# Conv chunk 0 interleaved with pool front 0, and the order of the weight stream changed

## The chip, the cores and the metric

The kernel runs on all 8 cores of one Trainium2 chip. Each core takes one prompt sequence of 2,048 tokens and 16 of the 128 short sample sequences (16 x 8 = 128 tokens), so 2,176 tokens in 17 tiles of 128, and every core runs the same program on its own tokens with the whole set of weights. The metric is the device time of the slowest core, in microseconds (us).

## What is computed

One layer of a decoder whose mixer has two branches on the same normalised input. Both take their input from one projection `w_in`, whose 4,096 columns are 512 for the pool branch (`u`), 512 each for `bg`, `cg`, `hv` of the conv branch, and 1,024 each for the two merge gates.

```
hn = rmsnorm(x, g_mix)
z = hn @ w_in                       # u | bg | cg | hv | gp | gc
pool_out, _ = pool_branch(u, ...)   # windows 2/4/8/16 over four groups of 128 channels,
                                    # mean minus the token itself, a 128x128 map per group, a scale
conv_out, _ = conv_branch(bg, cg, hv, ...)   # v = cg * hv; y = w0*v[t-2] + w1*v[t-1] + w2*v[t]; bg * y
merged = sigmoid(gp) * (pool_out @ w_pool_up) + sigmoid(gc) * (conv_out @ w_conv_out)
x = x + merged @ w_o
# then a SwiGLU feed-forward and a gated per-layer embedding, both behind a norm of their own
```

## The kernel before

One Python function writes, for each engine, the list of its instructions; the engine works its list strictly in the order in which it was written, and an instruction waits on semaphores for the ones that it depends on (`Em.op`, line 93 in every row of the profile; `Em.dma`, line 121). So the order of the calls in `build_nc` is the order of the work on every engine, and what is written later on one engine stands behind what is written earlier.

The stages around the change:

- **Norm of the input** (`s1_step`, `norm_front`, `norm_back`). A tile of x (128 tokens) is loaded on SP's queue into one of four buffers. ScalarE squares it and takes the root of the mean, VectorE takes the reciprocal (`reciprocal`) and, in the kernel before, scales the tile to bf16 (`tensor_scalar`); TensorE transposes it in eight pieces, and VectorE evicts the result, times `g_mix`, into `hnT`. A step writes the front of tile k-1 ahead of the back of tile k-2, so VectorE's list has reciprocal and scale of the next tile ahead of the eviction of this one. `norm_front` can scale on ScalarE too (`scale_eng="act"`); the last norm of the feed-forward does.
- **Pool front** (`s2_front(g)`, g = 0 to 3). Per block of tokens (four of 512, one of 128) eight matmuls with one weight of `w_in`, and ScalarE evicts them to a buffer of f32, `ubuf[g % 2]`; a few short matmuls for history and states follow. Front 0 calls `before_tb` ahead of each block, which writes the norm of the block's tiles.
- **Pool back** (`s2_back_pool(g)`, `s2_back_d(g)`) on GpSimd: g+1 passes of window sums over that buffer and a difference to `dbuf[g % 2]`. Then **`s2_gmm(g)`**: one matmul per block with the group's 128x128 map, evicted by ScalarE.
- **Conv chunk** (`s3_chunk(cc)`, cc = 0 to 3), one for each 128 channels, with three weights. Per block: three groups of eight matmuls, in the order C, H, B, each into its own PSUM bank. ScalarE evicts C (`csb`); VectorE multiplies H by it into V (`vbuf`); ScalarE makes the first tap from V; VectorE adds the second and third tap (`scalar_tensor_tensor`) and multiplies by B. A tail of 32 short matmuls gives the conv state.
- **Merge** (`s4_chunk(m)`, m = 0 to 7) with four weights each (gate, gate, `w_pool_up`, `w_conv_out`), and ScalarE's sigmoids.

PSUM has eight banks, and `nb()` hands them out in turn. Weights come as a stream: the list `WL` has them in the order of their use, `load_w()` takes the next, and `w_issue()` writes the loads on GpSimd's queue, at most eight ahead (`NSLOT`) of the count of finished ones, which `w_done` raises. Since the load stands in GpSimd's list, it stands behind the pool passes written ahead of it, and its own wait (the slot's last matmul) holds up the passes written behind it.

In the kernel before the stages are called like this (lines 655 to 661 and 731 to 742, the state outputs left out):

```
    s2_front(0, before_tb=lambda tb: s1_upto(tiles_of(tb)[-1]))
    s2_front(1)
    s2_back_pool(0); s2_back_d(0)
    s2_front(2)
    s2_back_pool(1); s2_back_d(1)
    s2_gmm(0)
    s2_back_pool(2); s2_back_d(2)
    s3_chunk(0)
    s2_front(3)
    s2_gmm(1)
    s2_back_pool(3); s2_back_d(3)
    s3_chunk(1); s2_gmm(2); s3_chunk(2); s2_gmm(3); s3_chunk(3)
```

Of the kernel before, what the change touches and what calls it, by code (L numbers as in the profile page):

```python
# [169 lines left out]
def build_nc():  # L170
# [55 lines left out]
    NSLOT = 8  # L226
# [59 lines left out]
    xin1 = []  # L286
# [95 lines left out]
    def nb():  # L382
        b = bankc[0] % 8
        bankc[0] += 1
        return b
# [10 lines left out]
    def wl_s3(cc):  # L396
        WL.append((wcol(w_in, 512 + cc * 128), 8))
        WL.append((wcol(w_in, 1024 + cc * 128), 8))
        WL.append((wcol(w_in, 1536 + cc * 128), 8))
    for g in range(3):  # L400
        WL.append((wcol(w_in, g * 128), 8))
    wl_s3(0)
    WL.append((wcol(w_in, 3 * 128), 8))
    for cc in range(1, 4):
        wl_s3(cc)
    for m_ in range(8):
        WL.append((wcol(w_in, 2048 + m_ * 128), 8))
        WL.append((wcol(w_in, 3072 + m_ * 128), 8))
# [7 lines left out]
    def w_issue():  # L416
        while wst["issued"] < len(WL) and wst["issued"] < wst["done"] + NSLOT:
# [2 lines left out]
            em.dma("pool", wslot[j % NSLOT][:, 0:kn, :], src_ap, Dw[j % NSLOT], writes=[Rw[j % NSLOT]])  # L420
            wst["issued"] += 1

    def load_w():
        j = wst["taken"]
        wst["taken"] += 1
        assert j < wst["issued"], (j, wst)
        return j % NSLOT

    def w_done(n):
        wst["done"] += n  # L430
        w_issue()

    def tiles_of(tb):
# [108 lines left out]
    def s1_step():  # L542
        k = s1k[0]
        s1k[0] += 1
        for kk in ([0, 1, 2] if k == 0 else [k + 2]):
            if kk < NT:
                em.dma("sp", xin1[kk % NX1][:, :], xtile(kk), Dxin1[kk % NX1], writes=[Rxin1[kk % NX1]])
        if 0 <= k - 1 < NT:
            i = (k - 1) % 2
            ix = (k - 1) % NX1  # L550
            norm_front(xin1[ix][:, :], Rxin1[ix], xn1[i], Rxn1[i])
        if 0 <= k - 2 < NT:
            i = (k - 2) % 2
            norm_back(xn1[i], Rxn1[i], 0, k - 2)
# [8 lines left out]
    def vs_view(buf):  # L563
        return buf[:, 2 + SEQ:LV].rearrange("p (s r) -> p s r", r=10)

    def s2_front(g, before_tb=None):
        ui = g % 2
        U = ubuf[ui]
        slot = load_w()
        for tb in range(5):  # L570
            if before_tb is not None:
                before_tb(tb)
            n = NB[tb]
            b = nb()
            mm_fm(b, n, slot, 8, lambda k, tb=tb, n=n: hnT[:, k, CB[tb]:CB[tb] + n], [Rh[t] for t in tiles_of(tb)])
            if tb < 4:
                em.op("act", "activation", dict(out=U[:, 15 + CB[tb]:15 + CB[tb] + 512], in_=psum[:, b, :], func=AF.Copy),
                      reads=[Rps[b]], writes=[Ru[ui]])
            else:
                em.op("act", "activation", dict(out=us_view(U)[:, :, 15:23],  # L580
                                                in_=psum[:, b, 0:128].rearrange("p (s j) -> p s j", j=8), func=AF.Copy),
                      reads=[Rps[b]], writes=[Ru[ui]])
        b = nb()
        for hh in range(2):
            em.op("pe", "transpose", dict(out=psum[:, b, hh * 120:(hh + 1) * 120],
                                          in_=stp[hh][0:120, g * 128:(g + 1) * 128], identity=identf[0:120, 0:120]),
                  reads=[Rconst, Ridentf], writes=[Rps[b]], sig=(hh == 1))
        em.op("act", "activation", dict(out=us_view(U)[:, :, 0:15],
                                        in_=psum[:, b, 0:240].rearrange("p (s r) -> p s r", r=15), func=AF.Copy),
              reads=[Rps[b]], writes=[Ru[ui]])  # L590
        b = nb()
        for j, t in enumerate([15, 16]):
            for k in range(8):
                em.op("pe", "matmul", dict(out=psum[:, b, j * 128:(j + 1) * 128], lhsT=hnT[:, k, t * 128:(t + 1) * 128],
                                           rhs=wslot[slot][:, k, :], start=(k == 0), stop=(k == 7)),
                      reads=[Rw[slot], Rh[t]], writes=[Rps[b]], sig=(k == 7 and j == 1))
        em.op("act", "activation", dict(out=ustage[:, :, g * 128:(g + 1) * 128],
                                        in_=psum[:, b, 0:256].rearrange("p (j c) -> p j c", j=2), func=AF.Copy),
              reads=[Rps[b]], writes=[Rust])
        w_done(1)  # L600

    Rhd_p = Res()

# [48 lines left out]
                                            scale=pscale[:, g:g + 1]),  # L652
                  reads=[Rps[b], Rconst], writes=[Rpo[g][tb]])

    s2_front(0, before_tb=lambda tb: s1_upto(tiles_of(tb)[-1]))
    s2_front(1)
    s2_back_pool(0); s2_back_d(0)
    s2_front(2)
    s2_back_pool(1); s2_back_d(1)
    s2_gmm(0)  # L660
    s2_back_pool(2); s2_back_d(2)

    csc = [0]

    def s3_chunk(cc):
        vi = cc % 2
        V = vbuf[vi]
        sl_b = load_w(); sl_c = load_w(); sl_h = load_w()
# [4 lines left out]
                                        in_=psum[:, b, 0:32].rearrange("p (s r) -> p s r", r=2), func=AF.Copy),  # L673
              reads=[Rps[b]], writes=[Rvpre[vi]])
        for tb in range(5):
            n = NB[tb]
            hres = [Rh[t] for t in tiles_of(tb)]
            rhs = lambda k, tb=tb, n=n: hnT[:, k, CB[tb]:CB[tb] + n]
# [39 lines left out]
        for j, t in enumerate([15, 16]):  # L718
            for wi_, sl in enumerate([sl_c, sl_h]):
# [6 lines left out]
        em.op("act", "activation", dict(out=ctm[:, :, :], in_=pv[:, :, 0, :], func=AF.Copy), reads=[Rps[b]], writes=[Rctm])  # L726
        em.op("dve", "tensor_tensor", dict(out=vstage[:, :, cc * 128:(cc + 1) * 128], in0=pv[:, :, 1, :], in1=ctm[:, :, :], op=ALU.mult),
              reads=[Rps[b], Rctm], writes=[Rvst])
        w_done(3)

    s3_chunk(0)
    s2_front(3)
    em.dma("sp", npp[:, :], ustage[113:128, 0, :], Dust, reads=[Rust], final=True)
    for s in range(16):
        em.dma("sp", nps[s, 7:15, :], ustage[s * 8:(s + 1) * 8, 1, :], Dust, reads=[Rust], final=True)
    s2_gmm(1)
    s2_back_pool(3); s2_back_d(3)
    s3_chunk(1)
    s2_gmm(2)
    s3_chunk(2)  # L740
    s2_gmm(3)
    s3_chunk(3)
    em.dma("sp", ncp[:, :], vstage[126:128, 0, :], Dvst, reads=[Rvst], final=True)
    for s in range(16):
        em.dma("sp", ncs[s, :, :], vstage[s * 8 + 6:s * 8 + 8, 1, :], Dvst, reads=[Rvst], final=True)
# [10 lines left out]
    def s4_chunk(m):  # L756
        sl_gp = load_w(); sl_gc = load_w(); sl_pu = load_w(); sl_co = load_w()
        for tb in range(5):
# [17 lines left out]
                  reads=[Rps[b4], Rs4[q + 1]], writes=[Rs4[q + 3]])  # L776
            em.op("pool", "tensor_tensor", dict(out=merged[:, m, c0:c0 + n], in0=t1[:, 0:n], in1=t2[:, 0:n], op=ALU.add),
                  reads=[Rs4[q + 2], Rs4[q + 3]], writes=[Rm[m][tb]])
        w_done(4)

    for m in range(8):
        s4_chunk(m)
# [42 lines left out]
    def s6_in(part, f0, nf, fl):  # L825
        wi = part % 2
        f = f0 + fl
        sl_g = load_w(); sl_u = load_w()
        if fl == 0:
            em.dma("pool", wfo[wi][:, 0:nf, :],  # L830
                   w_ffn_out[f0 * 128:(f0 + nf) * 128, :].rearrange("(f p) n -> p f n", p=128),
                   Dwfo[wi], writes=[Rwfo[wi]])
            if part == 4:
                em.dma("pool", wpg_sb[:, :, :], w_ple_gate.rearrange("(k p) n -> p k n", p=128), Dwpg, writes=[Rwpg])
                em.dma("pool", wple_sb[:, :, :], w_ple.rearrange("(k p) n -> p k n", p=128), Dwple, writes=[Rwple])
                em.dma("sp", gfin[:, :], g_final.partition_broadcast(128), Dgfin, writes=[Rgfin])
        for tb in range(5):
            n = NB[tb]
            c0 = CB[tb]
            hres = [Rh[t] for t in tiles_of(tb)]  # L840
            bg = nb(); mm_fm(bg, n, sl_g, 8, lambda k, c0=c0, n=n: hnT[:, k, c0:c0 + n], hres)
            bu = nb(); mm_fm(bu, n, sl_u, 8, lambda k, c0=c0, n=n: hnT[:, k, c0:c0 + n], hres)
            si = sgc6[0] % 2
            sgc6[0] += 1
            em.op("act", "activation", dict(out=sg6[si][:, 0:n], in_=psum[:, bg, 0:n], func=AF.Silu),
                  reads=[Rps[bg]], writes=[Rsg6[si]])
            em.op("dve", "tensor_tensor", dict(out=act_sb[:, fl, c0:c0 + n], in0=psum[:, bu, 0:n], in1=sg6[si][:, 0:n], op=ALU.mult),
                  reads=[Rps[bu], Rsg6[si]], writes=[Ract[fl][tb]])
        w_done(2)

    def s6_out(part, nf, t):
        wi = part % 2
# [148 lines left out]
```

How the kernel before makes its waits and increments, by code:

```python
        def thunk(eng, waits=waits, fn=fn, sig=sig, s=s):  # L102
            for (ws, wv) in waits:
                eng.wait_ge(ws.h, wv)
            ins = fn(eng)
            if sig:
                ins.then_inc(s.h, 1)
# [10 lines left out]
        def thunk(eng, waits=waits, out=out, in_=in_, kw=kw, dsem=dsem):  # L118
            for (ws, wv) in waits:
                eng.wait_ge(ws.h, wv)
            eng.dma_start(out=out, in_=in_, **kw).then_inc(dsem.h, 16)
# [12 lines left out]
        def thunk(eng):  # L134
            for (s, v) in lst:
                eng.wait_ge(s.h, v)
```

## Time and profile before

| what | value |
|---|---|
| time, median of 2 runs (lowest, highest) | 1123.68 us (1122.15, 1125.22) |
| the profiled execution's own time | 1122.99 us |
| its span on the slowest core (all cores) | 1121.4 us (1117.0 to 1121.4) |
| mean granted clock, slowest core (all cores) | 0.960 (0.960 to 0.971) |
| TensorE busy | 981.2 us, 87% of the span |
| VectorE, ScalarE, GpSimd busy | 483.4, 301.4, 279.1 us |
| chain that ended last: TensorE's share | 76% |

The busy time of an engine is the sum of its instructions; where TensorE is busy its matmuls may still come at the lower of its two clock levels (1.2 and 2.4 GHz, shown as 0.50 and 1.00 of full speed). All times in rows count from the start of the span. A row of the timeline merges neighbouring instructions of one kind and gives their count; the bracket says how long the engine had been idle before and what it was released by. "PE" is a matmul, "PEld" a weight load, which runs beside it.

### The profile page before, as it was taken

Reading aid. Unit: us, or ns where it says so; the run is one execution under the profiler, and the core shown is the slowest. Engines: PE = TensorE matmul, PEld = TensorE weight load, DVE = VectorE, ACT = ScalarE, POOL = GpSimd, SP = SyncE. Lnnn points to the kernel's source line nnn. Section 1 sums busy time; section 2 is a strip of 40 time slices with the busy share of each in tenths; the row PEclk is TensorE's granted clock in tenths of the full one; section 3 lists DMA queues with packets and bytes.
Section 4 is the critical chain, followed back from the end, with each engine's and each line's share of the span. In section 5 each row is a group of like instructions: output and inputs, shape, how many; then the busy total and the mean of one; then the engine's idle time right before and its main releaser. Section 6 shows DMA issues by size and latency. Waiting matters only on the chain.

```text
span 1121.4 us, 15660 instructions; the slowest of 8 cores (1117.0 to 1121.4 us)
## 1 busy us (share of the span) xinstructions
PE 981.2 (87%) x5286; PEld 481.0 (43%) x5386; DVE 483.4 (43%) x589; ACT 301.4 (27%) x537; POOL 279.1 (25%) x258
## 2 busy tenths in 40 slices
PE   0348697999999998989999999999999999767774
PEld 0224254554444454544444444444444444333332
DVE  0451256552222225862624514513522622773565
ACT  0342332332222222321011011011011011774554
POOL 4002999314343331001001011012011000004664
PEclk9957798999999999989999999999999999999998
DMA  9742104536335348443314136034733300001323
GB/s 143 161 124 19 10 12 39 48 40 86 29 34 52 29 38 170 132 104 38 48 20 50 26 39 71 5 38 48 122 36 30 48 1 1 1 7 48 115 94 136
DMA packets 109230, 64.32 MB, mean 57 GB/s; under 512 B 94735, under 2 KB 96911, under 8 KB 109136
## 3 DMA queue, kind: packets, MB, share of 16 engines
q0 software_dynamic: 93280, 32.64, 27.6%
q1 hardware_dynamic: 10322, 30.09, 8.1%
q10 hardware_dynamic: 5550, 0.58, 0.5%
q8 instruction: 45, 0.74, 0.3%
q14 instruction: 33, 0.27, 0.1%
HBM read 86.66 MB, written 9.50 MB: 86 GB/s over the span
## 4 chain that ended last, share of the span: by engine, by line
PE 76%; issue 7%; DVE 5%; ACT 4%; POOL 3%; DMA 2%; ACTq 2%; DVEq 0%; POOLq 0%; SPq 0%
PE psum L93 76%; DVE t L93 5%; ACT t L93 4%; POOL t L93 3%; DMA t<-xp 2%; ACTq L121 2%; ACT L93 0%; DMA t<-ppr 0%; DVEq L104 0%; ACTq L104 0%; POOL t L121 0%; POOLq L104 0%; SPq L120 0%; POOLq L120 0%
## 5 line engine op out<-in xcount | busy, mean ns | idle before, releaser
L93 PE MATMUL psum<-t,t 128*128 128x512 bf16 (+1 forms) x5286 | 981.2, 345 | 129.3 <-DVE t L93 76.0
L93 PEld LDWEIGHTS psum<-t,t 128*128 128x128 bf16 x5386 | 481.0, 100 | 628.9 <-issue 167.3
L93 DVE TENSOR_TENSOR t<-psum,t 128x1024 f32<-128x1024 f32 (+6 forms) x421 | 369.6, 881 | 506.8 <-PE psum L93 470.8
L93 ACT ACTIVATE t<-psum 128x128 f32<-128x128 f32 (+5 forms) x263 | 145.1, 553 | 628.6 <-PE psum L93 610.7
L93 POOL TENSOR_TENSOR t<-t,t 128x512 bf16<-128x512 f32 (+7 forms) x94 | 140.0, 1499 | 157.9 <-DVE t L93 142.1
L121 POOL DMA_DIRECT2D t<-w_ffn_in x44 | 38.8, 890 | 339.4 <-PE psum L93 339.4
L93 ACT ACTIVATE t<-t 128x1024 bf16<-128x1024 f32 (+2 forms) x128 | 83.6, 654 | 70.7 <-DVE t L93 49.5
L93 DVE SCALAR_TENSOR_TENSOR t<-t,t,t 128x512 f32<-128x512 f32 (+2 forms) x57 | 81.5, 1441 | 21.1 <-ACT t L93 17.4
L121 POOL DMA_DIRECT2D t<-w_in x32 | 28.7, 908 | 111.4 <-PE psum L93 101.4
L93 ACT ACTIVATE t<-t,t 128x1024 bf16<-128x1024 f32 (+2 forms) x37 | 32.7, 883 | 58.8 <-DVE t L93 58.8
L93 POOL TENSOR_TENSOR t<-t 128x2062 f32<-128x2062 f32 (+7 forms) x20 | 47.2, 2362 | 2.3
L93 ACT ACT_TABLE_LOAD x21 | 26.9, 1283 | 56.7 <-PE psum L93 30.5
L93 POOL MEMSET t<- 128x1 f32 (+6 forms) x36 | 4.0, 115 | 143.9 <-PE psum L93 140.2
L93 DVE RECIPROCAL t<-t 128x1 f32<-128x1 f32 (+1 forms) x60 | 9.6, 159 | 64.0 <-ACT t L93 64.0
L93 DVE TENSOR_SCALAR t<-t,t 128x1024 bf16<-128x1024 f32 x34 | 25.6, 754 | 4.1 <-DVE t L93 0.5
L93 DVE COPY t<-psum 128x256 bf16<-128x256 bf16 x17 | 4.9, 286 | 39.0 <-PE psum L93 39.0
L121 POOL DMA_DIRECT2D t<-w_ffn_out x6 | 4.6, 765 | 65.4 <-PE psum L93 65.4
L93 ACT ACTIVATION_READ_ACCUMULATOR t<-t 128x1 f32 x68 | 12.8, 188 | 0.0
L93 ACT ACTIVATE t<-psum,t 128x512 bf16<-128x512 f32 (+1 forms) x20 | 10.7, 635 | 0.0
L121 POOL DMA_DIRECT2D t<-w_pool_up x8 | 6.2, 774 | 12.5 <-PE psum L93 12.5
L121 POOL DMA_DIRECT2D t<-w_conv_out x8 | 6.2, 769 | 1.0 <-PE psum L93 1.0
L121 POOL DMA_DIRECT2D t<-w_pg x1 | 0.9, 908 | 0.9 <-POOLq L171 0.9
(8 smaller groups left out, 3.5 us busy)
## 6 DMA issues: line engine op xcount, KB each, us to landing
t<-xp SPq DMA_DIRECT2D x32, 512.0 KB, 4.1
t<-w_ffn_in POOLq DMA_DIRECT2D x44, 256.0 KB, 5.9
t<-w_in POOLq DMA_DIRECT2D x32, 256.0 KB, 7.4
yp<-t SPq DMA_DIRECT2D x16, 512.0 KB, 2.8
t<-w_ffn_out POOLq DMA_DIRECT2D x4, 1024.0 KB, 12.4
t<-w_o POOLq DMA_DIRECT2D x1, 2048.0 KB, 17.4
t<-w_ple_gate POOLq DMA_DIRECT2D x1, 2048.0 KB, 24.2
t<-ppr SPq DMA_DIRECT2D x16, 128.0 KB, 2.9
```

The costliest lines, as they stand in the source:

```text
L93: fn = (lambda eng, meth=meth, kw=kw: getattr(eng, meth)(**kw))
L121: eng.dma_start(out=out, in_=in_, **kw).then_inc(dsem.h, 16)
```

## The change

Four things change, all in the code that writes the lists.

1. The conv chunk becomes a generator (`s3_chunk_gen`) that stops ahead of each block. Front 0 now calls it after each of its own blocks (`after_tb`), so that block tb of conv chunk 0 is written right behind block tb of front 0, and the norm of the next four tiles behind both.
2. The norm of the input scales on ScalarE (`scale_eng="act"`): 17 multiplications of 128x1024 leave VectorE's list and stand in ScalarE's.
3. The order of the later calls: chunk 1 ahead of front 3, both `s2_gmm(0)` and `s2_gmm(1)` behind front 3, the backs of groups 2 and 3 behind these, then chunks 2 and 3 in one piece, then `s2_gmm(2)` and `s2_gmm(3)`.
4. The weight list follows that order, and `w_done` is told slots instead of a count, since weights are now finished in another order than they are taken: the count rises only over a closed row of finished ones.

```
-    for g in range(3):
-        WL.append((wcol(w_in, g * 128), 8))
-    wl_s3(0)
-    WL.append((wcol(w_in, 3 * 128), 8))
-    for cc in range(1, 4):
-        wl_s3(cc)
+    wl_u = lambda g: WL.append((wcol(w_in, g * 128), 8))
+    wl_u(0); wl_s3(0); wl_u(1); wl_u(2); wl_s3(1); wl_u(3); wl_s3(2); wl_s3(3)
...
-    def w_done(n):
-        wst["done"] += n
+    def w_done(*slots):
+        for sl in slots:
+            wflags[slot_idx[sl]] = True
+        while wst["done"] < len(WL) and wflags[wst["done"]]:
+            wst["done"] += 1
         w_issue()
...
-            norm_front(xin1[ix][:, :], Rxin1[ix], xn1[i], Rxn1[i])
+            norm_front(xin1[ix][:, :], Rxin1[ix], xn1[i], Rxn1[i], scale_eng="act")
...
-    def s2_front(g, before_tb=None):
+    def s2_front(g, before_tb=None, after_tb=None):
...
+            if after_tb is not None:
+                after_tb(tb)
...
-    s2_front(0, before_tb=lambda tb: s1_upto(tiles_of(tb)[-1]))
-    s2_front(1)
-    s2_back_pool(0); s2_back_d(0)
-    s2_front(2)
-    s2_back_pool(1); s2_back_d(1)
-    s2_gmm(0)
-    s2_back_pool(2); s2_back_d(2)
...
     def s3_chunk(cc):
+        for _ in s3_chunk_gen(cc):
+            pass
+
+    def s3_chunk_gen(cc):
...
         for tb in range(5):
+            yield tb
...
-    s3_chunk(0)
+    g3 = s3_chunk_gen(0)
+
+    def f0_before(tb):
+        s1_upto(tiles_of(tb)[-1])
+        if tb == 0:
+            next(g3)
+
+    def f0_after(tb):
+        try:
+            next(g3)
+        except StopIteration:
+            pass
+
+    s2_front(0, before_tb=f0_before, after_tb=f0_after)
+    s2_front(1)
+    s2_back_pool(0); s2_back_d(0)
+    s2_front(2)
+    s2_back_pool(1); s2_back_d(1)
+    s3_chunk(1)
     s2_front(3)
...
+    s2_gmm(0)
+    s2_back_pool(2); s2_back_d(2)
     s2_gmm(1)
     s2_back_pool(3); s2_back_d(3)
-    s3_chunk(1)
+    s3_chunk(2)
+    s3_chunk(3)
     s2_gmm(2)
-    s3_chunk(2)
     s2_gmm(3)
-    s3_chunk(3)
```

ScalarE's list at the first border between two blocks, before the change. `t_68` is the buffer of front 0, `t_89` and `t_90` are loaded tiles of x, `t_92` and `t_93` the tiles in bf16, `t_66` the column of statistics:

```order
L93 ACTIVATE t_92,t_66<-t_88 128x1024
L93 ACTIVATE t_66<-t_66 128x1
L93 ACTIVATE t_68<-psum 128x512
L93 ACTIVATE t_93,t_66<-t_89 128x1024
L93 ACTIVATE t_66<-t_66 128x1
```

The same place after the change. `t_74` is V, `t_75` the evicted C, `t_77` the first tap, `t_63` the conv's coefficients:

```order
L93 ACTIVATE t_92,t_66<-t_88 128x1024
L93 ACTIVATE t_66<-t_66 128x1
L93 ACTIVATE t_92<-t_88,t_66 128x1024
L93 ACTIVATE t_74<-psum 128x16x2
L93 ACTIVATE t_68<-psum 128x512
L93 ACTIVATE t_75<-psum 128x512
L93 ACTIVATE t_77<-t_74,t_63 128x512
L93 ACTIVATE t_93,t_66<-t_89 128x1024
L93 ACTIVATE t_66<-t_66 128x1
L93 ACTIVATE t_93<-t_89,t_66 128x1024
```

Between the block's eviction and the square of the next tile now stand the eviction of C and the first tap, and each tile has its scaling (`t_92<-t_88,t_66`) here.

TensorE's list at the same place after the change (`t_57` and `t_58` are the identities of the transposes, `t_44` is `hnT`, `t_48` the weight of U, `t_50`, `t_51`, `t_49` those of C, H and B); before it, only the row with `t_48` stood between the transposes:

```order
L93 MATMUL psum<-t_57,t_93 128x128 x8
L93 MATMUL psum<-t_58,t_96 128x32
L93 MATMUL psum<-t_44,t_48 128x512 x8
L93 MATMUL psum<-t_44,t_50 128x512 x8
L93 MATMUL psum<-t_44,t_51 128x512 x8
L93 MATMUL psum<-t_44,t_49 128x512 x8
L93 MATMUL psum<-t_57,t_92 128x128 x8
```

So three more groups of eight stand between a block's evicted tiles and the transposes of the next ones.

GpSimd's list around back 2 and back 3, a piece of the difference (`t_70` to `t_73` are buffers of the pool passes, `t_68` and `t_69` those of the fronts, `t_48` to `t_55` slots of weights):

```order
 L93 TENSOR_TENSOR t_73<-t_71,t_69 128x128
+L121 DMA t_54<-w_in 128x8x128
+L121 DMA t_55<-w_in 128x8x128
+L121 DMA t_48<-w_in 128x8x128
+L121 DMA t_49<-w_in 128x8x128
 L93 TENSOR_TENSOR t_70<-t_68 128x2062
...
 L93 TENSOR_TENSOR t_72<-t_70,t_68 128x128
-L121 DMA t_51<-w_in 128x8x128
-L121 DMA t_52<-w_in 128x8x128
-L121 DMA t_53<-w_in 128x8x128
-L121 DMA t_54<-w_in 128x8x128
 L93 TENSOR_TENSOR t_70<-t_69 128x2062
```

Four issues moved from between back 2 and back 3 to ahead of back 2 (first row: the end of back 1); they are other weights than before, and the wait of the last of them is for front 3. Behind back 3 the list of issues now begins with the merge stage's `w_pool_up`, where it began with three weights of `w_in`.

## Rows read from the trace of the kernel before

**Rows 1.** The page's 40 slices of 28 us, TensorE's busy share in tenths:

```profile
PE   0348697999999998989999999999999999767774
```

**Rows 2.** Who TensorE waited for, first 250 us: total, times, longest:

```profile
PE psum L93 <- DVE t L93: 69.7, 20, 29.6
```

**Rows 3.** Timeline of the third block: start, us, engine, line, operation, count [idle before, releaser]:

```profile
72.18 1.22 DVE L93 TENSOR_TENSOR t<-psum,t 128x1024 bf16<-128x1024 bf16 x1
...
73.54 4.43 PE L93 MATMUL psum<-t,t 128*128 128x512 bf16 x16 [2.19 <-DVE t L93]
...
87.71 0.14 PEld L93 LDWEIGHTS psum<-t,t 128*128 128x128 bf16 x2 [2.42 <-issue]
...
93.64 19.99 PE L93 MATMUL psum<-t,t 128*128 128x128 bf16 x140 [1.48 <-DVE t L93]
```

**Rows 4.** Timeline, the marks between front 1 and the merge stage:

```profile
105.71 0.87 POOL L121 DMA_DIRECT2D t<-w_in  x1 [7.58 <-ACT t L93]
...
121.89 2.72 PE L93 MATMUL psum<-t,t 128*128 128x512 bf16 x5 [8.26 <-ACT t L93]
...
124.80 10.38 PE L93 MATMUL psum<-t,t 128*128 128x512 bf16 x34 [0.19 <-ACT t L93]
...
160.52 2.67 ACT L93 ACTIVATE t<-psum,t 128x512 bf16<-128x512 f32 x5
...
245.23 1.28 ACT L93 ACT_TABLE_LOAD   x1 [1.38 <-PE psum L93]
```

**Rows 5.** Timeline, a block of chunk 3 with GpSimd idle: V, tap, product, next V:

```profile
233.51 0.69 DVE L93 TENSOR_TENSOR t<-psum,t 128x512 f32<-128x512 f32 x1 [0.81 <-PE psum L93]
...
234.30 0.72 ACT L93 ACTIVATE t<-t,t 128x512 f32<-128x512 f32 x1 [1.94 <-DVE t L93]
...
236.83 0.69 DVE L93 TENSOR_TENSOR t<-psum,t 128x512 bf16<-128x512 f32 x1
...
238.69 0.69 DVE L93 TENSOR_TENSOR t<-psum,t 128x512 f32<-128x512 f32 x1 [1.17 <-PE psum L93]
```

**Rows 6.** Timeline, the late norm stage, where ScalarE scales:

```profile
960.29 1.04 ACT L93 ACTIVATE t<-t 128x1024 bf16<-128x1024 f32 x1
...
961.82 0.16 DVE L93 RECIPROCAL t<-t 128x1 f32<-128x1 f32 x1 [1.45 <-ACT t L93]
...
962.08 1.15 ACT L93 ACTIVATE t<-t,t 128x1024 bf16<-128x1024 f32 x1 [0.36 <-DVE t L93]
...
963.13 1.04 ACT L93 ACTIVATE t<-t 128x1024 bf16<-128x1024 f32 x1
```

**Rows 7.** Windows: stretch, its us, busy us (count) by engine, PEclk, DMA, GB/s:

```profile
74.00:78.00 4.00, 3.97 (x16) 1.74 (x14) 0.00 (x0) 0.79 (x2) 0.00 (x0) 0.50 0.46 131
...
96.00:97.00 1.00, 1.00 (x11) 0.77 (x9) 0.00 (x0) 0.20 (x1) 0.00 (x0) 0.74 0.00 0
...
130.00:131.00 1.00, 1.00 (x5) 0.35 (x4) 0.00 (x0) 0.00 (x0) 0.86 (x2) 0.68 0.00 0
```

**Rows 8.** The page's groups: the scaling of a tile on VectorE:

```profile
L93 DVE TENSOR_SCALAR t<-t,t 128x1024 bf16<-128x1024 f32 x34 | 25.6, 754 | 4.1 <-DVE t L93 0.5
```

**Rows 9.** Windows, the last short groups of chunk 3:

```profile
240.00:243.30 3.30, 3.30 (x57) 3.22 (x57) 2.39 (x4) 0.78 (x3) 0.88 (x1) 1.00 0.02 5
```

**Rows 10.** Timeline of GpSimd from back 2 on; DMA issues to landing:

```profile
142.19 15.21 POOL L93 TENSOR_TENSOR t<-t 128x2062 f32<-128x2062 f32 x6
...
167.46 3.56 POOL L121 DMA_DIRECT2D t<-w_in  x4
...
202.36 2.71 POOL L121 DMA_DIRECT2D t<-w_in  x3 [0.45 <-issue]
...
t<-w_pool_up POOLq DMA_DIRECT2D x1, 128.0 KB, 3.0
```

**Rows 11.** Timeline, the start of chunk 3 on TensorE:

```profile
219.36 26.81 PE L93 MATMUL psum<-t,t 128*128 128x512 bf16 x162 [0.39 <-DVE t L93]
```

**Rows 12.** Timeline, TensorE between chunk 1 and chunk 2:

```profile
192.32 26.66 PE L93 MATMUL psum<-t,t 128*128 128x512 bf16 x155 [4.12 <-DVE t L93]
```

More of the change, by code:

```diff
@@ L421, in w_issue @@
             wst["issued"] += 1
+    slot_idx = {}
+    wflags = [False] * len(WL)
     def load_w():
@@ L426, in load_w @@
         assert j < wst["issued"], (j, wst)
+        slot_idx[j % NSLOT] = j
         return j % NSLOT
-    def w_done(n):
-        wst["done"] += n
+    def w_done(*slots):
[3 more added lines that the diff above has]
+            wst["done"] += 1
         w_issue()
@@ L599, in s2_front @@
               reads=[Rps[b]], writes=[Rust])
-        w_done(1)
+        w_done(slot)
     Rhd_p = Res()
@@ L728, in s3_chunk @@
               reads=[Rps[b], Rctm], writes=[Rvst])
-        w_done(3)
-    s3_chunk(0)
+        w_done(sl_b, sl_c, sl_h)
+    g3 = s3_chunk_gen(0)
[14 more added lines that the diff above has]
+    s3_chunk(1)
     s2_front(3)
@@ L778, in s4_chunk @@
                   reads=[Rs4[q + 2], Rs4[q + 3]], writes=[Rm[m][tb]])
-        w_done(4)
+        w_done(sl_gp, sl_gc, sl_pu, sl_co)
     for m in range(8):
@@ L848, in s6_in @@
                   reads=[Rps[bu], Rsg6[si]], writes=[Ract[fl][tb]])
-        w_done(2)
+        w_done(sl_g, sl_u)
     def s6_out(part, nf, t):
```

## The prediction, made before the changed kernel ran

> **What bounds the kernel now.** I read the slices first, then what TensorE waits for, then the rows of time up to 250 us. [rows 1] TensorE is at nine tenths or more nearly everywhere except in the first eight slices of 28 us and the last few, and the diff touches only the first 245 us; later rows move as a block. [rows 2] In the first 250 us TensorE waits 69.7 us for VectorE, in 20 waits, of which the longest, 29.6, is the kernel's start. [rows 3] shows what most of the others are: front 0 of the pool branch goes block by block of 512 tokens. A block's matmuls start at 73.54 and are over, with the next tile's transposes, after 4.4; the next block can start only at 87.71, when four more tiles have been normalised. A period is 14.2 us. The first block waits for a load of x, and the change leaves the order of those loads alone, so its start is taken as unchanged.
>
> For the sum I use two marks [rows 4]. M1 = 105.7: GpSimd issues the next weight, for which front 1 must have left TensorE (the row names ScalarE's eviction, which ends beside it). M2 = 245.2: the first sigmoid's table load, one gate product into the merge stage. After M2 nothing is changed. Between them 139.5 us pass. So the question is by how much M1 gets later, and by how much M1 to M2 gets shorter.
>
> **Part 1, the interleaved blocks (M1 gets later).** In each block TensorE now has four groups (U, C, H, B) where it had one. I follow the order on ScalarE: U's eviction, C's eviction, the first tap (it reads V), and only then the squares of the next four tiles. V needs the third group, H. So the next norm cannot start under the matmuls; it starts after the third group. This is the step the prediction rests on.
>
> Let h be the time from a block's first matmul until V starts. From V on, with durations of a quiet conv block [rows 5]: the tap starts 0.8 after V and takes 0.7, so the square starts at h+1.5 and ends its root by h+3.0. But VectorE reaches the reciprocal only after the last product, which starts 3.3 after V and takes 0.7: h+4.0. Then the norm with ScalarE scaling, as the late norm stage of the same kernel has it [rows 6]: scale 0.26 after the reciprocal, the next square 1.05 later (h+5.3), then one tile per 2.84 (963.13 less 960.29). The fourth square is at h+11.0, its reciprocal 1.53 later, h+12.5, the eviction of the block's last tile right behind, and TensorE starts 1.36 after that (72.18 to 73.54, [rows 3]): h+14.0 is the period.
>
> h depends on the clock. At the high level three groups, 24 matmuls, take 5.2 (233.51 to 238.69, [rows 5]), 0.216 each; h = 5.5 with 0.3 for the way to VectorE. At the low level they take twice that, 10.3, and h = 10.6. Rows show both: dense work from 93.64 had the high level some 2.9 us on (0.74 of the stretch from 96), dense work from 124.80 only some 5.9 on (0.68 of the stretch from 130), and the eight matmuls from 73.54 were at 0.50 to their end at 78 [rows 3, 4, 7]. The dense stretches here are 32 matmuls long, so I take the middle, 4.4 us at the low level, which is 10.2 matmuls, and 13.8 at the high: 4.4 + 3.0 + 0.3 = 7.7. The period becomes 21.7 instead of 14.2, three times: **+22.5** (all high: period 19.5, +15.9; all low: 24.6, +31.2).
>
> The page "ScalarE: Activation LUTs" of the Trainium skill, under its rules for kernel authors, gives multiplications to VectorE, which speaks against moving the scale. The trace agrees: 754 ns on VectorE [rows 8], 1.05 us from scale to next square on ScalarE [rows 6].
>
> Tile 16, before the last block: 93.64 follows 87.71 by 5.9 now [rows 3]. Then its eviction stands behind the conv block's last product: h + 4.0 + 1.4 = 13.1. **+7.2.** The short groups C, H, B of 128 tokens and the tail of chunk 0 are new ahead of front 1: 24 and 32 matmuls of 128 columns, 56 in all, which chunk 3 does in 3.3 (57 recorded in 3.30, [rows 9]). Against that the last short group of U and what follows it, 2.9 at the low level in [rows 3] (93.64 to the clock's rise in [rows 7]), gain some 0.7 if the clock is up by then: **+2.6**. M1 is later by 22.5 + 7.2 + 2.6 = 32.3, at 138.0.
>
> **Part 2, from M1 to M2.** One chunk of 24 us is gone, but GpSimd's chain is not shorter. Counted from M1 with [rows 4]: back 0 still stands between the evictions of front 2 and their buffer, so TensorE resumes at +16.2 (121.89), with its 8.3 us of idle time kept, now with chunk 1. Chunk plus front took 35.4 (124.80 to gmm 1, whose first eviction is at 160.52, 0.3 after its matmul): front 3 is through at +51.6. Three weight issues wait for chunk 1 and the fourth for front 3, and back 2 stands behind them: it starts at +53.0 (0.5 to pass the wait, as from TensorE's end to M1, and 0.9 to issue, as in [rows 10]). Back 2 and back 3 take 202.36 - 142.19 - 3.56 = 56.6 [rows 10], the step to the next issue included, and end at +109.6; only then is the merge stage's first w_pool_up issued, which in the kernel before came after the last pass too, but long before it was needed. It lands 3.0 later [rows 10]: **+112.6**. TensorE by itself: +51.6, gmm 0 and 1 together 4.5 (ScalarE needs 2.67 for five evictions, [rows 4], and eight banks hold the rest), two chunks of 24.1 (219.36 to M2, less the gate product's 1.73, [rows 4, 11]), gmm 2 and 3 2.7, the gate product 1.7: +108.7, plus stalls at the end of a chunk under GpSimd's passes, of which [rows 12] shows 4.1 in one piece. Both chains end near +113, against 139.5: **-26.5** (bounds: +109 if GpSimd is quicker and nothing stalls, +117 with two such stalls).
>
> The weight list's new order and the flags of w_done cost nothing by themselves: the first eight weights are issued at the same point and the next four at the end of front 0, front 1, front 2 and the idle time, some 25 us, before chunk 1 needs the first of them; without that cover one landing, 3 us for half a weight in [rows 10] and so perhaps 6, would show once.
>
> Sum: +32.3 - 26.5 = +5.8 us on the profiled execution's 1123.0, which is 0.7 below the median of the runs shown: 1129.
>
> **The rivals.** (a) *The matmuls do hide under the norms.* For it: TensorE is idle for most of 40 us (69.7 less 29.6) just there [rows 2]. If the block's period stayed at 14.2, +22.5 would go: 1107; with tile 16's step hidden as well, 1100. Against it: each engine works its list in order, and the square stands behind the tap. (b) *Slower: the clock stays low through the interleaved part.* For it: the stretch from 74 to 78 shows 0.50 throughout, though TensorE is busy in 3.97 of its 4 us [rows 7]. Price: 8.7 for the three periods, 2.9 for the last, 3 for the short groups, 4 in front 1, 18.6 in all: 1148, over 2% slower. It decides if no block of 32 matmuls sees the high level; one that does gives back 2.9. Against it: the dense stretches after 93.64 and 124.80 both rose within 6 us, and these last 9 or more. (c) *Chunks 2 and 3 back to back under back 2 and back 3.* The stall of 4.1 in [rows 12] is ended by VectorE, at a chunk's end while back 3 runs. Chunks 2 and 3 would both end so, with no front or gmm between them for VectorE to catch up in; some 7 more than I allowed puts the merge at M1 + 120: 1136. The page "SBUF — State Buffer" of the Trainium skill, in its table of rules, says that of a VectorE operation with two SBUF inputs and a GpSimd one the later fully blocks. By that rule both chunks stall so and the time is that of (c); the rows show such stalls, not the lock.
>
> **How the numbers follow.** Forecast (sum, own range 1120 to 1139): 0.68. (a) 0.12, (b) 0.07, (c) 0.13. Two per cent, about what a measurement of this kernel can tell from no change, is 1101 and 1146. Below 1101 lies the best part of (a), 0.05; above 1146 most of (b) and a sum of bad ends of the bounds, 0.08; within, 0.87. For 8 in 10 I go from 1109, leaving out most of (a), to 1141, leaving out (b). The bounds of the parts (-6.6 and +8.7 for the clock, -4 and +4 for part 2) fit inside.
>
> **What would show it.** In the trace after: block starts on TensorE some 22 us apart, with the first square after the tap; M1 near 138; 8 us of idle TensorE before chunk 1; w_pool_up issued near M1 + 109, right behind GpSimd's last pass, and the first sigmoid near 250. Squares that start under the third group, or periods near 14, make part 1 wrong; 0.50 in all of the first 130 us gives (b); an idle TensorE of more than 6 us at the end of chunk 2 gives (c). A merge that starts well before GpSimd's last pass ends would make part 2 wrong.

## The result, and the profile after

The changed kernel takes **1132.76 us** (median), the kernel before 1124.9 beside it on the same chip: a ratio of 1.0068, with a 95% interval from 1.0056 to 1.008, so 7.6 us slower and inside the 2 per cent that count as no change here. The forecast was 1129, with a range from 1109 to 1141. In some executions one die ran at a lower clock than the other; such executions and cores are left out throughout, which leaves two of the experiments one timed execution each and so no interval.

The profiled execution took 1132.18 us, its span is 1130.6 (core 4), against 1123.0 and 1121.4. The slices of the page, TensorE's busy share and its granted clock in tenths, to be read beside [rows 1]:

```profile
PE   0445869979999998989999999999999999867774
...
PEclk9976989989999999989999999999999999998998
```

The holes still lie in the first slices, now nine of them. What TensorE waits for in the first 255 us (total, times, longest), beside [rows 2]:

```profile
PE psum L93 <- ACT t L93: 69.7, 16, 32.4
PE psum L93 <- DVE t L93: 20.7, 7, 4.5
```

Most of the wait has changed its name: it was 69.7 for VectorE and 9.8 for ScalarE before, and is 69.7 for ScalarE and 20.7 for VectorE now. Without the kernel's start (29.6 and 32.4) it is 49.9 before and 58.0 after. The second long block, a timeline of all engines, beside [rows 3] (start, us, engine, line, operation, count, [idle before, releaser]):

```profile
68.02 1.01 PE L93 MATMUL psum<-t,t 128*128 128x512 bf16 x2 [1.75 <-DVE t L93]
...
74.96 0.69 DVE L93 TENSOR_TENSOR t<-psum,t 128x512 f32<-128x512 f32 x1 [7.08 <-PE psum L93]
75.75 0.72 ACT L93 ACTIVATE t<-t,t 128x512 f32<-128x512 f32 x1 [2.00 <-DVE t L93]
76.37 1.04 ACT L93 ACTIVATE t<-t 128x1024 bf16<-128x1024 f32 x1
...
78.69 0.69 DVE L93 TENSOR_TENSOR t<-psum,t 128x512 bf16<-128x512 f32 x1
79.30 0.15 DVE L93 RECIPROCAL t<-t 128x1 f32<-128x1 f32 x1
...
87.81 0.17 DVE L93 RECIPROCAL t<-t 128x1 f32<-128x1 f32 x1 [1.51 <-ACT t L93]
...
89.66 3.62 PE L93 MATMUL psum<-t,t 128*128 128x512 bf16 x8 [2.13 <-DVE t L93]
```

V at 74.96, the tap, and only then the square of the next tile (76.37); the reciprocal (79.30) behind the product (78.69). The next block starts 21.64 after this one. The marks behind front 0, beside [rows 4] (timelines of TensorE, GpSimd and ScalarE):

```profile
111.81 9.03 PE L93 MATMUL psum<-t,t 128*128 128x512 bf16 x39 [2.14 <-DVE t L93]
124.13 21.94 PE L93 MATMUL psum<-t,t 128*128 128x128 bf16 x197 [3.29 <-DVE t L93]
154.54 5.73 PE L93 MATMUL psum<-t,t 128*128 128x512 bf16 x14 [8.47 <-ACT t L93]
...
137.98 0.88 POOL L121 DMA_DIRECT2D t<-w_in  x1 [4.95 <-ACT t L93]
...
190.78 14.52 POOL L93 TENSOR_TENSOR t<-t 128x2062 f32<-128x2062 f32 x6
...
253.09 1.28 ACT L93 ACT_TABLE_LOAD   x1 [1.20 <-PE psum L93]
```

M1 is 137.98 and M2 is 253.09. The end of that stretch, beside [rows 10] and [rows 12] (timelines of TensorE, VectorE and GpSimd):

```profile
243.61 0.43 PE L93 MATMUL psum<-t,t 128*128 128x512 bf16 x2 [2.55 <-DVE t L93]
248.53 5.72 PE L93 MATMUL psum<-t,t 128*128 128x512 bf16 x19 [4.49 <-DVE t L93]
...
242.77 0.89 DVE L93 TENSOR_TENSOR t<-psum,t 128x512 bf16<-128x512 f32 x2
244.26 4.16 DVE L93 SCALAR_TENSOR_TENSOR t<-t,t,t 128x128 f32<-128x128 f32 x2 [0.60 <-ACT t L93]
248.53 0.62 DVE L93 TENSOR_TENSOR t<-psum,t 128x128 bf16<-128x128 f32 x2
...
243.14 5.14 POOL L93 TENSOR_TENSOR t<-t,t 128x2048 bf16<-128x2048 f32 x2 [0.20 <-POOL t L93]
248.36 0.82 POOL L121 DMA_DIRECT2D t<-w_pool_up  x1
```

TensorE waits 2.55 and 4.49 at the end of chunk 3, while GpSimd's last passes run; VectorE's two short taps there take 4.16 and end beside the passes (248.42 and 248.28). The merge's first `w_pool_up` is issued right behind them.

Both brackets name VectorE, but for the second wait the code says otherwise. The two matmuls at 243.61 are the end of gmm 2, whose bank VectorE's product had to leave (first row of VectorE, through at 243.46 with the product, at 243.66 with the last block's V). The matmul at 248.53 is the first of gmm 3 (`s2_gmm`):

```
            em.op("pe", "matmul", dict(out=psum[:, b, 0:n], lhsT=wg_sb[:, g, :], rhs=dd[:, CB[tb]:CB[tb] + n],
                                       start=True, stop=True),
                  reads=[Rwg, Rd[di]], writes=[Rps[b]])
```

It reads the difference `dd` that back 3 writes last (through at 248.28), and a bank that VectorE's V had left at 243.66. So this wait is for GpSimd itself, and TensorE goes on 0.25 behind it; the bracket names the engine that signalled last ahead of the matmul. The next matmul of gmm 3 needs the bank of VectorE's last product (248.53), which would have held it up to about the same time.

For the experiments I use two stretches of one core. **F** is from the start of front 0's first block to M1, **G** from M1 to M2. The first block's start scatters with the loads of x, so F leaves it out. Of before (core 2) the start is this row of TensorE's timeline:

```profile
45.10 4.11 PE L93 MATMUL psum<-t,t 128*128 128x512 bf16 x16 [8.62 <-DVE t L93]
```

F is 105.71 - 45.10 = 60.6 before (58.7 to 59.5 on the seven other cores), G is 139.5. After: the first block starts at 46.44, F = 91.5 and G = 115.1. All F and G below are differences of such rows, on the slowest core (in e1, e5 and e9 on core 4); each ratio is to the kernel before, run beside it on the same chip.

| kernel | F | G | time to before, 95% interval |
|---|---|---|---|
| before | 60.6 | 139.5 | 1 |
| changed | 91.5 | 115.1 | 1.0068 (1.0056 to 1.008) |
| e1: scaling back on VectorE | 87.4 | 115.4 | 1.0044 (1.0026 to 1.0061) |
| e2: before, scaling on ScalarE | 65.5 | 139.7 | 1.0024 (1.0009 to 1.0040) |
| e3: finer turns | 68.6 | 114.7 | 1105.4 us, once |
| e8: finer turns, scaling on VectorE | 62.0 | 114.8 | 0.9816 (0.9787 to 0.9844) |
| e5: chunk 0 behind front 0 | 87.7 | 114.7 | 1126.1 us, once |
| e4: back 2 ahead of chunk 1 | 91.7 | 113.5 | 1.0059 (1.0039 to 1.0078) |
| e6: chunk 1 ahead of front 2 | 92.0 | 104.2 | 0.9972 (0.9957 to 0.9986) |
| e9: short passes in back 2 and 3 | 91.9 | 108.1 | 0.9993 (0.9976 to 1.001) |
| e7: e8 and e6 together | 64.5 | 104.4 | 0.9719 (0.9700 to 0.9738) |

### The profile page after: what moved, and what is told of

It reads as the page before. It is cut to its first block, busy times and chain, and to the rows that moved or that the text cites. A ratio compares the mean times of both kernels' runs of the same rounds, so it can differ in the third digit from the quotient of the medians.

```text
span 1130.6 us, 15597 instructions; the slowest of 8 cores (1118.7 to 1130.6 us)
## 1 busy us (share of the span) xinstructions
PE 979.7 (87%) x5288; PEld 479.6 (42%) x5386; DVE 470.6 (42%) x572; ACT 319.7 (28%) x554; POOL 281.2 (25%) x258
## 4 chain that ended last, share of the span: by engine, by line
PE 76%; issue 6%; ACT 5%; DVE 4%; POOL 3%; ACTq 2%; DMA 2%; DVEq 0%; POOLq 0%; SPq 0%
PE psum L93 76%; ACT t L93 5%; DVE t L93 4%; POOL t L93 3%; ACTq L121 2%; DMA t<-xp 2%; ACT L93 0%; DMA t<-ppr 0%; DVEq L104 0%; ACTq L104 0%; POOL t L121 0%; POOLq L104 0%; SPq L120 0%; POOLq L120 0%
## 5 line engine op out<-in xcount | busy, mean ns | idle before, releaser
L93 PE MATMUL psum<-t,t 128*128 128x512 bf16 (+1 forms) x5288 | 979.7, 345 | 139.7 <-ACT t L93 83.5
L93 POOL TENSOR_TENSOR t<-t,t 128x512 bf16<-128x512 f32 (+7 forms) x94 | 142.6, 1528 | 157.2 <-DVE t L93 144.2
L93 ACT ACTIVATE t<-t,t 128x1024 bf16<-128x1024 f32 (+2 forms) x54 | 52.2, 966 | 65.2 <-DVE t L93 65.2
L93 DVE TENSOR_SCALAR t<-t,t 128x1024 bf16<-128x1024 f32 x17 | 12.8, 753 | 1.8
## 6 DMA issues: line engine op xcount, KB each, us to landing
t<-w_ffn_out POOLq DMA_DIRECT2D x4, 1024.0 KB, 12.9
```

Of the source, the lines that this page charges most:

```text
L93: fn = (lambda eng, meth=meth, kw=kw: getattr(eng, meth)(**kw))
```

## The experiments

My theory: F is set by the order on ScalarE and VectorE, where the next norm stands behind the conv block's last group, and by the place of the scaling; G by TensorE's own list, its idle time ahead of chunk 1, and GpSimd. Rivals: the matmuls and the norms don't fit beside each other at all; the weights issued behind GpSimd's last pass set the merge's start; the stalls at the end are the last block's own chain.

### The place of the scaling: e1 and e2

e1, on the changed kernel, and e2, the same edit the other way round on the kernel before:

```
-            norm_front(xin1[ix][:, :], Rxin1[ix], xn1[i], Rxn1[i], scale_eng="act")
+            norm_front(xin1[ix][:, :], Rxin1[ix], xn1[i], Rxn1[i])
```

> The changed kernel with one part undone: the norm of the input scales on VectorE again. Theory (each engine works its list in order, and the chain from a block's third group over V, the tap, the reciprocals and the evictions sets the period): the last product still holds VectorE to h+4.0, then one tile costs 2.07 us on VectorE instead of 2.84 on ScalarE, so the period is h+12.5 instead of h+14.0, about 20.3 instead of 21.8; three periods give -4.6 us, and the first block may start up to 1 us earlier: ratio to before about 1.002. Rival (TensorE's clock or its four groups set the period): no change, 1.007.

> The kernel before with one part of the change alone: the norm of the input scales on ScalarE. Theory: the square follows the block's one eviction as before, but four tiles at 2.84 end 1.5 us later than four at 2.07 on VectorE: period 15.7 instead of 14.2, +4.5 us for three, and the first block up to 1 us later: ratio 1.004 to 1.005. Rival (the scale on ScalarE frees VectorE and costs nothing): 1.000 or below.

F fell by 4.1 in e1 and rose by 4.9 in e2. Timelines show why; e1 (core 4), VectorE:

```profile
75.42 0.15 DVE L93 RECIPROCAL t<-t 128x1 f32<-128x1 f32 x1
75.68 0.75 DVE L93 TENSOR_SCALAR t<-t,t 128x1024 bf16<-128x1024 f32 x1
76.34 1.22 DVE L93 TENSOR_TENSOR t<-psum,t 128x1024 bf16<-128x1024 bf16 x1
77.48 0.15 DVE L93 RECIPROCAL t<-t 128x1 f32<-128x1 f32 x1
```

and e2, ScalarE:

```profile
65.85 1.04 ACT L93 ACTIVATE t<-t 128x1024 bf16<-128x1024 f32 x1
...
67.63 1.15 ACT L93 ACTIVATE t<-t,t 128x1024 bf16<-128x1024 f32 x1 [0.36 <-DVE t L93]
68.69 1.04 ACT L93 ACTIVATE t<-t 128x1024 bf16<-128x1024 f32 x1
```

One tile per 2.06 us with the scaling on VectorE (77.48 less 75.42), one per 2.84 with it on ScalarE (68.69 less 65.85), because there square, root, scaling and next square stand in one line and wait for VectorE's reciprocal between. So the second edit of the change costs some 4 to 5 us of F by itself; the ratios of the whole time give 2.7 each way, with intervals that reach to 4.5 and beyond. The page "ScalarE: Activation LUTs" of the Trainium skill, under its rules for kernel authors, leaves multiplications to VectorE: the runs agree.

### Does interleaving hide anything? e5, e3, e8

e5 takes the turns away: front 0 alone, then chunk 0 in one piece, the rest as changed.

```
-    s2_front(0, before_tb=f0_before, after_tb=f0_after)
+    s2_front(0, before_tb=lambda tb: s1_upto(tiles_of(tb)[-1]))
+    s3_chunk(0)
```

> The changed kernel with the interleaving alone undone: front 0 runs as before, with the scale still on ScalarE, and chunk 0 as a whole right behind it; the order of the other calls and of the weights as changed. Theory (interleaving hides nothing, since the next norm waits for the third group anyway): the period falls from 21.8 to 15.7 and tile 16's step to 6, which gives back some 25 us, and chunk 0 costs 24 behind it: within 4 us of the changed kernel, ratio to before 1.002 to 1.008. Rival (the interleaving does hide a good part of chunk 0 under the norms): 15 to 20 us slower than the changed kernel, ratio 1.02 or more.

TensorE in e5 (core 4), two blocks of front 0 and what follows its last long one:

```profile
59.73 4.42 PE L93 MATMUL psum<-t,t 128*128 128x512 bf16 x16 [1.75 <-DVE t L93]
...
75.42 4.43 PE L93 MATMUL psum<-t,t 128*128 128x512 bf16 x16 [1.75 <-DVE t L93]
...
97.03 42.93 PE L93 MATMUL psum<-t,t 128*128 128x128 bf16 x296 [1.48 <-DVE t L93]
```

F is 87.7, **3.8 less than with the turns**. So turns of a whole block hide nothing: F of e2 and the 24.1 us of one chunk would be 89.6, e5 needs 87.7 and the changed kernel 91.5.

e3 makes the turns finer: after each of the four groups U, C, H and B one step of the norm is written, so that squares stand between the evictions and no longer behind the tap. e8 is the same with the scaling on VectorE.

```
             bc = nb(); mm_fm(bc, n, sl_c, 8, rhs, hres)
+            if cc == 0:
+                yield tb
             bh = nb(); mm_fm(bh, n, sl_h, 8, rhs, hres)
+            if cc == 0:
+                yield tb
             bb = nb(); mm_fm(bb, n, sl_b, 8, rhs, hres)
+            if cc == 0:
+                yield tb
...
     def f0_after(tb):
-        try:
-            next(g3)
-        except StopIteration:
-            pass
+        for j in range(4):
+            if s1k[0] < NT + 2:
+                s1_step()
+            try:
+                next(g3)
+            except StopIteration:
+                pass
```

> The changed kernel with its lists written in finer turns: after each of a block's four groups (U, C, H, B) one step of the norm of the next block, and the conv's evictions and taps behind the fourth step. The work is the same, only its place in the lists differs. Theory (the order in the lists keeps the norms from running under the matmuls): ScalarE then sets the period with four tiles at 2.84 and some 2.5 of evictions and tap, about 14 instead of 21.8, -23 us, and tile 16's step shrinks by 6: near 1104, ratio 0.982; at the low clock throughout the four groups alone take 17.7 and the ratio is about 0.99. Rival (ScalarE and VectorE have no room for more work in a block whatever its order): periods stay above 20, ratio 1.005 or more.

> The finer turns of norm steps and groups, with the scale on VectorE. Theory: VectorE sets the period with four tiles at 2.07 and 3.7 of conv work, about 12, and ScalarE no longer at 14: some 6 us below the same with the scale on ScalarE, ratio 0.977. If TensorE's clock stays low the four groups and four transposes take 17.7 and the place of the scale makes no difference.

F falls to 68.6 and 62.0 (62.0 to 65.5 on the eight cores of e8). Like with like, in the middle of the eight cores, e8 pays 5.5 more in F than the kernel before (64.6 against 59.1) and e3 4.1 more than e2 (68.1 against 64.1): some 19 and 20 of chunk 0's 24 us are hidden. So the room was there, and the rival that the work doesn't fit is out; what was missing is the place in the list. The norm costs its some 14 us per block either way, and the matmuls now run under it; the timeline is shown for e7 below.

### What sets the merge's start: e4, e6, e9

e4 writes gmm 0 and back 2 ahead of chunk 1, so that GpSimd is done and `w_pool_up` issued earlier:

```
+    s2_gmm(0)
+    s2_back_pool(2); s2_back_d(2)
     s3_chunk(1)
     s2_front(3)
-    s2_gmm(0)
-    s2_back_pool(2); s2_back_d(2)
```

> The changed kernel with the first matmuls of group 0 and the pool back of group 2 written ahead of chunk 1 again, where the kernel before had them; all else as changed. Theory of part 2 (GpSimd's chain, which waits for front 3 with a weight issue ahead of back 2, sets the merge stage's start): GpSimd ends some 12 us earlier after M1, at +97 instead of +110, chunk 3 runs without it, and the merge starts at +110 instead of +115: -4 to -5 us, ratio near 1.003. Rival (TensorE's own list sets it): -1 us or nothing, 1.006.

Timeline of e4 (core 6, M1 at 134.31), the end of the stretch:

```profile
231.32 0.82 POOL L121 DMA_DIRECT2D t<-w_pool_up  x1
...
240.71 0.73 PE L93 MATMUL psum<-t,t 128*128 128x512 bf16 x3 [2.94 <-DVE t L93]
...
242.71 6.57 PE L93 MATMUL psum<-t,t 128*128 128x512 bf16 x18 [1.27 <-DVE t L93]
...
247.80 1.28 ACT L93 ACT_TABLE_LOAD   x1 [1.14 <-PE psum L93]
```

The weight is issued at M1 + 97.0 instead of M1 + 110.4, and back 3 is through as much earlier, but G fell by 1.6 only (by some 2.4 on four other cores), where the theory had 4 to 5 and the rival 1 or nothing. The rows show what took over. At 240.71 three matmuls run where the changed kernel ran two, so the first of gmm 3 no longer waits for back 3; the next one waits 1.27, for VectorE's last product. VectorE is late there though GpSimd has stopped: its pair of taps at 227.80 took 4.12 beside the passes, the pairs after 231.4 take 1.61, but it has not caught up. So in the changed kernel two chains end together, back 3 by way of gmm 3 and VectorE's last product, and taking one away shows the other. The issue of `w_pool_up` is neither: in the merge stage's list the gate product, which the first sigmoid needs, stands ahead of the product with `w_pool_up`, and TensorE runs through both without a gap.

e6 writes back 1 and chunk 1 ahead of front 2 (and the weights in that order), so that chunk 1 fills the hole in which TensorE waited for back 0:

```
     s2_back_pool(0); s2_back_d(0)
-    s2_front(2)
     s2_back_pool(1); s2_back_d(1)
     s3_chunk(1)
+    s2_front(2)
+    s2_gmm(0)
+    s2_back_pool(2); s2_back_d(2)
     s2_front(3)
...
-    s2_gmm(0)
-    s2_back_pool(2); s2_back_d(2)
     s2_gmm(1)
```

> The changed kernel with another order of calls behind front 1, and the weight list to match: back 0, back 1, chunk 1, front 2, the matmuls of group 0, back 2, front 3, those of group 1, back 3, chunks 2 and 3. Front 2, whose buffer back 0 still reads, no longer stands between front 1 and chunk 1, so TensorE's 8.7 us of idle time there should go, and GpSimd's chain no longer waits for front 3 ahead of back 2. Theory: the merge starts near M1 + 100 instead of +115: -14 us, ratio 0.995. Rival (VectorE under GpSimd's passes sets the pace of the chunks, so stalls return elsewhere): -5 us or less, 1.002.

TensorE in e6 (core 7, M1 at 137.77):

```profile
124.81 44.11 PE L93 MATMUL psum<-t,t 128*128 128x128 bf16 x319
169.50 60.25 PE L93 MATMUL psum<-t,t 128*128 128x128 bf16 x393 [0.58 <-DVE t L93]
231.82 0.43 PE L93 MATMUL psum<-t,t 128*128 128x512 bf16 x2 [2.06 <-DVE t L93]
236.73 23.45 PE L93 MATMUL psum<-t,t 128*128 128x512 bf16 x98 [4.48 <-DVE t L93]
```

The idle time of 8.5 is gone, the two stalls at the end stay, and G falls by 10.9 (14 were expected), the whole kernel by 0.96 per cent (1.0068 to 0.9972), which is the same 10.8 us. On TensorE it is 8.5 for the hole, 0.5 for shorter stalls, and some 2.5 for the clock: behind the hole the changed kernel's matmuls came at 0.50 (12 in 5.06 us from 154.54), in e6 the clock is 1.00 from 124 to 229; some 0.7 is lost again behind the last stall. It was a hole that the order of the calls made, in the kernel before [rows 4] as after. But e6 also starts back 2 without a wait for front 3, so GpSimd's chain is shorter by 11.6 (`w_pool_up` at M1 + 98.8), and gmm 3 still waits 4.48 for its end: what filling the hole would have won with GpSimd's chain as it was, e6 does not show.

e9 asks who makes the two stalls. The long passes of back 2 and back 3 are cut to 128 columns:

```
+    def hi(g):
+        return 15 + SEQ if g < 2 else 143
+
...
-            em.op("pool", "tensor_tensor", dict(out=dst[:, lo:15 + SEQ], in0=src[:, lo:15 + SEQ],
-                                                in1=src[:, lo - sh:15 + SEQ - sh], op=ALU.add),
+            em.op("pool", "tensor_tensor", dict(out=dst[:, lo:hi(g)], in0=src[:, lo:hi(g)],
+                                                in1=src[:, lo - sh:hi(g) - sh], op=ALU.add),
```

> The changed kernel with the long passes of back 2 and back 3 on GpSimd cut to 128 columns (1,904 or more of the some 2,060 columns are left out, so the last two groups of the pool branch are not computed). It asks who makes the two stalls at the end of the interval, 2.9 us ahead of 243.61 and 4.7 ahead of 248.53 in the changed kernel. Theory: VectorE's taps wait for GpSimd's passes (two short taps of 128 columns took 4.16 us and ended beside one); without the passes both stalls go, the taps take their quiet time, and front 1's end to the first sigmoid shrinks from 115.8 by 7.6 to about 108, the time from 1.0068 to about 1.000 of the kernel before. The 8.7 us idle ahead of chunk 1 stay, since back 0 and back 1 are whole. Rival: the stalls are the way through the last block itself (product, taps, eviction, in order), with or without GpSimd; then they stay above 5 us in sum and the stretch above 113.

Timeline of e9 (core 4, M1 at 132.28) at the place where the changed kernel stalls:

```profile
234.85 0.81 DVE L93 SCALAR_TENSOR_TENSOR t<-t,t,t 128x128 f32<-128x128 f32 x2 [0.60 <-ACT t L93]
...
236.20 7.08 PE L93 MATMUL psum<-t,t 128*128 128x512 bf16 x32 [0.35 <-DVE t L93]
...
240.35 1.28 ACT L93 ACT_TABLE_LOAD   x1
```

The two short taps take 0.81 where they took 4.16, both stalls are gone but for 0.35, G is 108.1, so 7.0 less: as much as the 2.55 + 4.49 of the changed kernel. The stalls are GpSimd's doing, and the rival (the last block's own chain) is out. e9 takes away both ways at once, gmm 3's wait for back 3 and VectorE's slow taps; e4 takes away the first alone and keeps 4.2 us of stall (2.94 + 1.27). That e4 won 1.6 and not the 2.8 by which its stalls shrank is not settled.

### Together: e7

e7 has the finer turns, the scaling on VectorE, and e6's order.

> All three together: finer turns, scale on VectorE, chunk 1 ahead of front 2. If the two parts are independent (one sets when front 1 is through, the other how long the merge takes from there), the gains add: about 34 us and 14 us below the changed kernel, near 1085, ratio 0.965. If GpSimd's chain or VectorE under it becomes the bound, the second gain is lost and it stays near 0.977.

It takes 1093.22 us, 0.9719 of the kernel before (0.9700 to 0.9738), and beats both kernels; near 1085 was expected. By F and G the gains add: 27.0 and 10.7 off the changed kernel's 1132.8 give 1095. One block of e7 (core 4), all engines:

```profile
61.65 5.74 PE L93 MATMUL psum<-t,t 128*128 128x512 bf16 x24 [2.59 <-DVE t L93]
62.15 0.72 ACT L93 ACTIVATE t<-t,t 128x512 f32<-128x512 f32 x1 [3.52 <-DVE t L93]
...
65.55 1.05 ACT L93 ACTIVATE t<-t 128x1024 bf16<-128x1024 f32 x1
...
68.26 4.95 PE L93 MATMUL psum<-t,t 128*128 128x128 bf16 x40 [0.87 <-DVE t L93]
...
74.22 1.81 DVE L93 TENSOR_TENSOR t<-psum,t 128x1024 bf16<-128x1024 bf16 x2
...
75.69 1.86 PE L93 MATMUL psum<-t,t 128*128 128x512 bf16 x4 [2.48 <-DVE t L93]
```

The period is 14.04 us (75.69 less 61.65), with the 32 matmuls of all four groups and 32 transposes in it, where the kernel before needed 14.2 for a block of front 0 alone. The tap at the head of the block (62.15) belongs to the conv block ahead of it, and the first square (65.55) runs while TensorE is in its groups.

## Why the prediction was right, and where it was off

**Part 1, the period.** Right: the squares come behind the tap, three periods take 111.81 - 46.44 = 65.4, against 42.6 before (87.71 in [rows 3] less 45.10), so **+22.8** for a forecast of +22.5. Inside a period two errors of some 0.7 cancel by luck in the block shown: V came at h = 6.9 and not 7.7 (7.5 and 7.9 in the blocks beside it), and from V on it took 14.7 and not 14.0 (14.1 and 14.3 beside it): the square at h + 1.4, the reciprocal at h + 4.3, the last reciprocal at h + 12.9, and TensorE 1.85 behind that.

**The clock.** Windows of the changed kernel (stretch, its us, busy us and count by engine, granted clock, DMA share, GB/s), beside [rows 7]:

```profile
46.40:50.00 3.60, 3.56 (x9) 1.31 (x10) 0.00 (x0) 0.06 (x1) 0.00 (x0) 1.00 0.54 162
...
68.00:70.50 2.50, 2.26 (x5) 0.89 (x7) 0.00 (x0) 0.00 (x0) 0.00 (x0) 0.50 0.55 185
71.00:77.00 6.00, 5.96 (x34) 2.83 (x32) 0.71 (x2) 2.45 (x4) 0.00 (x0) 1.00 0.00 1
90.00:94.40 4.40, 4.40 (x12) 1.52 (x11) 0.00 (x0) 0.60 (x1) 0.00 (x0) 0.50 0.34 119
```

The second and the third block began at 1.2 GHz and rose to 2.4 GHz within the dense groups, at 70.9, 2.9 us on, and at 94.8, 5.2 us on. The first row shows 1.00, but its nine matmuls took 3.56 us, 0.4 each, like the twelve in 4.40 at 0.50; the trace's first entry of the clock lies at 50.45, where it goes to 1.00, and ahead of it a row shows 1.00 for want of an entry. So by its matmuls the first block was slow too, for 4.0 us. The middle of 4.4 that I took lies among the three; rival (b), a clock that stays low, is out.

**Tile 16 and the short groups.** Tile 16's step went from 5.9 to 12.3 (124.13 less 111.81): **+6.4** for a forecast of +7.2. From there to M1 it is 13.9 now and 12.1 before [rows 3, 4]: **+1.8** for +2.6. The sum of F is +30.9 for +32.3. M1 hit 138.0 all the same, by luck, since the first block started 1.3 later than on the core that was shown before, which the forecast took as unchanged.

**Part 2.** G is 115.1, where 113 was forecast: **-24.4** for -26.5. This is the term that was off, and for a reason that matters. I held two chains to end near +113. GpSimd's came out as worked: back 2 at M1 + 52.8 (+53.0 forecast), `w_pool_up` at M1 + 110.4 (+109.6). TensorE's list without stalls was worked out as +108.7, and e9, where next to nothing stalls, has 108.1. What was wrong is the link between the two. I let the landing of `w_pool_up`, 3.0, follow GpSimd's last pass, and counted gmm 3 in TensorE's list as if it were free of that pass. But gmm 3 reads what back 3 writes: TensorE goes on at M1 + 110.55, 0.25 behind the pass, and gmm 3 and the gate product take 4.6 from there, the first nine matmuls of them at 0.50 (3.27 us from 248.53). So the merge did start behind GpSimd's last pass, but by way of gmm 3 and not of the weight, and the term mis-sized is what follows the pass: 4.7 behind the issue where 3.0 stood, with the issue 0.8 later. Counted on TensorE it is 7.0 of stall in two pieces, where I had allowed one piece of 4.1. That the sum still came within 2.1 is partly luck, since a landing that nobody waited for stood in for work that was left out.

**Rival (c)** had half of the cause right: VectorE is late under GpSimd's passes at the end of the last chunk, which is the first stall (2.55); at the second its product came as late as back 3, for which gmm 3 waits there. It had the price too high, since TensorE waited at the end of chunk 3 only; the time would have been 1136 with 7 more than I allowed, and 3 more came. Where the taps have their quiet time, the stalls are gone (e9). The page "SBUF — State Buffer" of the Trainium skill, under "SBUF: two separate sides", says that a VectorE operation with two SBUF inputs and a GpSimd operation hold the same ports in turn and that the later one blocks entirely. The trace agrees: two taps of 0.81 took 4.16 and ended 0.14 behind the passes.

**Rival (a)**, hidden matmuls, is not what this order does, but e3 and e8 show that it is one order away: the argument against it ("the square stands behind the tap") named the very thing to change.

**The rest.** After M2 the changed kernel took 1.3 us more than before (1130.6 - 253.09 = 877.5, 1121.4 - 245.23 = 876.2); cores and executions differ by as much. So of the 9.2 between the two profiled executions 30.9 - 24.4 = 6.5 lie in F and G, 1.3 ahead of the first block and 1.3 behind M2. The forecast of +5.8 is to be set beside the 6.5. The core shown before has the longest F of its eight; in the middle of the eight cores F rises by 33.6 and G falls by 25.3, 8.2 together, so there each part was off by some 1.2, and both the same way.

## What to carry to other kernels

When two streams of work are interleaved on engines that work their lists in order, look for the first instruction of the next round on each engine and for what stands ahead of it: here it stood behind a tap that needs the round's last matmul group, and turns of a whole block hid nothing (3.8 us slower than no turns), while turns after every group hid some 20 of 24 us. Where an engine has a hole because another's result is late, the piece of independent work belongs into that hole, not ahead of it or behind it (e6, 10.9 us, with a shorter chain on GpSimd in it). And the engine that a wait's bracket names is no proof that it is the one waited for: here VectorE was named, and the code shows a result of GpSimd. Where two chains end together, taking one away shows the other (e4: 1.6 us; both away, e9: 7.0).

## What the runs showed of the hardware that I had not expected

- VectorE's taps beside GpSimd's passes are not just somewhat slower. Two of 128 columns took 4.16 us and 0.81 without the passes, and were through 0.14 us behind them; a price per instruction cannot be read from the mean, here it was the rest of the pass that happened to run.
- The first block of front 0 starts anywhere between 39.4 and 47.8 us in the cores read here, in kernels that load x in the same order. That is as large as the effect of the change, so a mark for such a comparison must lie behind it.
- A granted clock of 1.00 in a row is not always a matmul's pace: ahead of the trace's first entry of the clock (50.45) nine matmuls took 3.56 us, as slow as at 0.50. By their matmuls all four long blocks of the changed kernel began slow, and equal blocks rose after different times, 4.0, 2.9, 5.2 and 3.5 us.
